# A hybrid RG-LRU and attention block: 64 rows of softmax sums for attentions 0 and 1, one 64-row product a head

### What is the reference?

```python
def rms_norm(x, g):
    xf = x.astype(jnp.float32)
    y = xf * lax.rsqrt(jnp.mean(xf * xf, axis=-1, keepdims=True) + EPS)
    return (y * g.astype(jnp.float32)).astype(x.dtype)
...
def mla(q_lat, kv_lat, k_rope_raw, positions, q_a_norm, w_q_b, kv_a_norm, w_kv_b):
    bsz, s, _ = q_lat.shape
    q = (rms_norm(q_lat, q_a_norm) @ w_q_b).reshape(bsz, s, MLA_HEADS, QK_NOPE_DIM + QK_ROPE_DIM)
    ...
    kv = (rms_norm(kv_lat, kv_a_norm) @ w_kv_b).reshape(bsz, s, MLA_HEADS, QK_NOPE_DIM + V_HEAD_DIM)
    k_nope, v = kv[..., :QK_NOPE_DIM], kv[..., QK_NOPE_DIM:]
    ...
        sc = (jnp.einsum('bqhd,bkhd->bhqk', qn, k_nope)
              + jnp.einsum('bqhd,bkd->bhqk', qp, k_pe)).astype(jnp.float32) * scale
        q_chunk = (blk * Q_BLOCK + jnp.arange(Q_BLOCK)) // CHUNK
        mask = key_chunk[None, :] <= q_chunk[:, None]
        sc = jnp.where(mask[None, None], sc, -1e30)
        p = jax.nn.softmax(sc, axis=-1).astype(v.dtype)
        return jnp.einsum('bhqk,bkhd->bqhd', p, v)
...
def reference(x, positions, ...):
        f = swiglu(rms_norm(h, g_ffn1_pre[l]), w_ffn1_gate[l], w_ffn1_up[l], w_ffn1_down[l])
        h = h + 0.5 * rms_norm(f, g_ffn1_post[l])
        m = hybrid_mixer(rms_norm(h, g_mix_pre[l]), ...)   # [RG-LRU | mla] @ w_out
        h = h + rms_norm(m, g_mix_post[l])
        f = swiglu(rms_norm(h, g_ffn2_pre[l]), w_ffn2_gate[l], w_ffn2_up[l], w_ffn2_down[l])
        h = h + 0.5 * rms_norm(f, g_ffn2_post[l])
```

### What does the change do?

For attentions 0 and 1 a pair's streamed values become [64 | 64 ones | 64], 192 columns instead of 160. The value product has 128 columns, 64 rows of values and 64 of sums. VectorE transposes 64 rows, and one product of 64 rows normalises the head; the two 64-row buffers lie in upper halves of RSQ and RSKV. The values of tiles 0 and 1 are stored twice: wide in a new DRAM tensor Ve (which attentions 0 and 1 read), and in the old form in Vd (which attentions 2 to 7 read), by two strided stores out of the wide buffer. Two memsets in pass 4 give the buffers their old layout of ones back. Some buffers move to make room.

```diff
--- before.py
+++ after.py
@@ -407,6 +407,7 @@
     KTd = dram("KTd", [NT, 8, 64, T], BF16)
     KRd = dram("KRd", [NT, 32, T], BF16)
     Vd = dram("Vd", [NT, 4, 128, 640], BF16)
+    Ve = dram("Ve", [2, 4, 128, 768], BF16)
     YLd = dram("YLd", [NT, 4, 128, T], BF16)
     x3, h13, h23, out3 = [t.rearrange("(c p) t -> p c t", p=128) for t in (xT, h1, h2, outT)]
 
@@ -483,8 +484,9 @@
         TBL = f32(92672, T)
         QM = [(f32(93696, T), f32(94720, T)), (f32(95744, T), f32(96768, T))]
         QTS = chunks16(97792, 4)
-        VS = [b16(99840, 640), b16(100480, 640)]
-        SQL = chunks16(101120, 5)
+        VS = [b16(99840, 640), b16(100608, 640)]
+        VE = [b16(99840, 768), b16(100608, 768)]
+        SQL = chunks16(101376, 5)
 
         KV0 = 40448
         KVN0 = 6656
@@ -493,9 +495,9 @@
         VV = [b16(KVP[b] + 4096, 2560).rearrange("p (s x) -> p s x", s=4) for b in range(NT)]
         ATT1 = 93696
         PAIR_Q = [b16(o, 1024).rearrange("p (h t) -> p h t", h=2) for o in (81408, 82432)]
-        UNITS = (48640, 50304, 51968, 85504)
+        UNITS = (48640, 50432, 52224, 85504)
         UNITS2 = (58880, 60544)
-        PT01 = [b16(o, T) for o in (53632, 54144, 30720, 31232)]
+        PT01 = [b16(o, T) for o in (54016, 30720, 31232, 31744)]
         PT2 = [b16(o, T) for o in (53760, 54272, 62208, 103936)]
 
         def unit_keys(a, p):
@@ -504,7 +506,7 @@
 
         def unit_values(a, p):
 
-            return b16((UNITS if a < 2 else UNITS2)[p] + 1024, 640).rearrange("p (s x) -> p s x", s=4)
+            return b16((UNITS if a < 2 else UNITS2)[p] + 1024, 768 if a < 2 else 640).rearrange("p (s x) -> p s x", s=4)
 
         def streamed(a, kc):
 
@@ -541,14 +543,21 @@
         def values_and_ones(a, kc, h):
 
             if streamed(a, kc):
-                return unit_values(a, unit_place(a, h // 2, kc // 4))[:, kc % 4, 64 * (h % 2):64 * (h % 2) + 96]
+                wide = 128 if a < 2 else 96
+                return unit_values(a, unit_place(a, h // 2, kc // 4))[:, kc % 4, 64 * (h % 2):64 * (h % 2) + wide]
             o = 640 * (kc % 4) + 160 * (h // 2) + 64 * (h % 2)
             return b16(KVP[kc // 4] + 4096 + o, 96)
 
-        def both_heads(V):
+        def both_heads(V, ones):
 
             ap = V[:, 0:64]
-            return bass.AP(ap.tensor, ap.offset, [[ROW, 128], [160, 4], [96, 2], [1, 64]])
+            return bass.AP(ap.tensor, ap.offset, [[ROW, 128], [128 + ones, 4], [64 + ones, 2], [1, 64]])
+
+        def values_stored(i, s):
+
+            return 16 * (2 * i + s // 2 + 2 * (2 * i + s // 2 if i < 2 else 4))
+
+        SUMS, INVERSE = RSQ[64:128, :], RSKV[64:128, :]
 
 
         d_vec, d_bd, d_pw, d_tbl = sem("d_vec"), sem("d_bd"), sem("d_pw"), sem("d_tbl")
@@ -927,7 +936,14 @@
                     if 36 <= v < 40:
                         s = v - 36
                         e.wait_ge(s_vo, 4 * i + s + 1)
-                        e.dma_start(out=Vd[i, s, :, :], in_=VS[s % 2]).then_inc(d_vs[s % 2], 16)
+                        if i < 2:
+                            e.dma_start(out=Ve[i, s, :, :], in_=VE[s % 2]).then_inc(d_vs[s % 2], 16)
+                            dst = Vd[i, s, :, :].rearrange("p (j x) -> p j x", j=4)
+                            src = VE[s % 2].rearrange("p (j x) -> p j x", j=4)
+                            e.dma_start(out=dst[:, :, 0:96], in_=src[:, :, 0:96]).then_inc(d_vs[s % 2], 16)
+                            e.dma_start(out=dst[:, :, 96:160], in_=src[:, :, 128:192]).then_inc(d_vs[s % 2], 16)
+                        else:
+                            e.dma_start(out=Vd[i, s, :, :], in_=VS[s % 2]).then_inc(d_vs[s % 2], 16)
                     if v >= 29 and (v - 29) % 6 == 0 and (v - 29) // 6 < 4:
                         c = (v - 29) // 6
                         e.wait_ge(s_yl, 4 * i + c + 1)
@@ -963,8 +979,8 @@
                     e.wait_ge(d_kts[0], 16 * 2 * (a + 1))
                     e.wait_ge(d_kts[1], 16 * 2 * (a + 1))
                     e.wait_ge(d_krs, 16 * (a + 1))
-                    e.wait_ge(d_vs[0], 16 * 2 * (a + 1))
-                    e.wait_ge(d_vs[1], 16 * 2 * (a + 1))
+                    e.wait_ge(d_vs[0], values_stored(a + 1, 0))
+                    e.wait_ge(d_vs[1], values_stored(a + 1, 0))
                     e.dma_start(out=KT[a][0:64, :, :], in_=KTd[a, :, :, :].rearrange("h p t -> p h t")).then_inc(d_kv[a], 16)
                     e.dma_start(out=KT[a][64:96, :, :], in_=KRd[a, :, :].unsqueeze(1).broadcast_to([32, 8, T])).then_inc(d_kv[a], 16)
                     if a > 2:
@@ -986,13 +1002,16 @@
                     if j == 0:
                         for b in (0, 1):
                             e.wait_ge(d_kts[b], 16 * 2 * (a + 1))
-                            e.wait_ge(d_vs[b], 16 * 2 * (a + 1))
+                            e.wait_ge(d_vs[b], values_stored(a + 1, 0))
                         e.wait_ge(d_krs, 16 * (a + 1))
                     if old is None:
                         e.dma_start(out=unit_keys(a, p)[96:100, :, :], in_=later[:, 0:1024].rearrange("p (h t) -> p h t", h=2)).then_inc(d_un[p], 16)
                     e.dma_start(out=unit_keys(a, p)[0:64, :, :], in_=KTd[t, 2 * j:2 * j + 2, :, :].rearrange("h p t -> p h t")).then_inc(d_un[p], 16)
                     e.dma_start(out=unit_keys(a, p)[64:96, :, :], in_=KRd[t, :, :].unsqueeze(1).broadcast_to([32, 2, T])).then_inc(d_un[p], 16)
-                    e.dma_start(out=unit_values(a, p), in_=Vd[t, :, :, 160 * j:160 * j + 160].rearrange("s p x -> p s x")).then_inc(d_un[p], 16)
+                    if a < 2:
+                        e.dma_start(out=unit_values(a, p), in_=Ve[t, :, :, 192 * j:192 * j + 192].rearrange("s p x -> p s x")).then_inc(d_un[p], 16)
+                    else:
+                        e.dma_start(out=unit_values(a, p), in_=Vd[t, :, :, 160 * j:160 * j + 160].rearrange("s p x -> p s x")).then_inc(d_un[p], 16)
 
                 def load_pair(a, j):
 
@@ -1189,7 +1208,7 @@
                     qlo = max(0, kc * 128 - a * T)
                     ps = take(("pv", a, h)) if kc == 0 else bank(("pv", a, h))
                     e.wait_ge(s_p, G + 1)
-                    e.matmul(ps[0:96, qlo:T], lhsT=values_and_ones(a, kc, h), rhs=pt(a, t)[:, qlo:T], start=kc == 0, stop=kc == nkc - 1).then_inc(s_pv, 1)
+                    e.matmul(ps[0:128 if a < 2 else 96, qlo:T], lhsT=values_and_ones(a, kc, h), rhs=pt(a, t)[:, qlo:T], start=kc == 0, stop=kc == nkc - 1).then_inc(s_pv, 1)
 
                 def attention(a, t):
                     if t < 32 * (a + 1):
@@ -1437,10 +1456,14 @@
                     if v == 24:
                         if i > 0:
                             e.wait_ge(s_qn, 3 * i)
+                        if i > 5:
+                            e.wait_ge(s_y, 8 * (i - 5))
                         rstd(("q", i), 384, RSQ)
                     if v == 26:
                         if i > 0:
                             e.wait_ge(s_kvn, 2 * i)
+                        if i > 5:
+                            e.wait_ge(s_y, 8 * (i - 5))
                         rstd(("kv", i), 256, RSKV)
                     if 27 <= v < 31:
                         for h in (2 * (v - 27), 2 * (v - 27) + 1):
@@ -1458,8 +1481,8 @@
                         s = v - 35
                         e.wait_ge(s_vp, 4 * i + s + 1)
                         if 2 * i + s // 2 > 0:
-                            e.wait_ge(d_vs[s % 2], 16 * (2 * i + s // 2))
-                        e.activation(out=both_heads(VS[s % 2]), in_=bank(("vp", i, s)).rearrange("p (j e d) -> p j e d", j=4, e=2), func=AF.Copy).then_inc(s_vo, 1)
+                            e.wait_ge(d_vs[s % 2], values_stored(i, s))
+                        e.activation(out=both_heads(VE[s % 2], 64) if i < 2 else both_heads(VS[s % 2], 32), in_=bank(("vp", i, s)).rearrange("p (j e d) -> p j e d", j=4, e=2), func=AF.Copy).then_inc(s_vo, 1)
                     for c in range(4):
                         lru_step(i, c, v - 18 - 6 * c)
 
@@ -1816,7 +1839,23 @@
                     elif h == 0 and a == 3:
                         e.wait_ge(s_ss, NORM[("kv", NT - 1)] + 1)
                         for b in (0, 1):
-                            e.wait_ge(d_vs[b], 16 * 2 * NT)
+                            e.wait_ge(d_vs[b], values_stored(NT, 0))
+                    if a < 2:
+                        Y, den, num = ym(a, h // 2), 64 * (1 - h % 2), 64 * (h % 2)
+                        first = SUMS.rearrange("p (b c) -> p b c", c=32)[:, :, 0:1]
+                        if h == 0:
+                            e.wait_ge(s_qn, 3 * (a + 6))
+                            e.wait_ge(s_kvn, 2 * (a + 6))
+                        e.transpose(out=SUMS, in_=ps[den:den + 64, :]).then_inc(s_vc, vc.tick())
+                        e.wait_ge(s_vc, vc.n)
+                        e.reciprocal(out=first, in_=first).then_inc(s_vc, vc.tick())
+                        e.wait_ge(s_vc, vc.n)
+                        if hh > 0:
```

(11 more changed lines are left out.)

### What does the profiler show before the change?

The page is one execution under the profiler, slowest core; times in us unless marked ns, Lnnn a source line. Parts: engine busy times, 40 slices in busy tenths (PEclk is TensorE's granted clock), DMA queues, the critical chain, the costliest instruction groups (busy, mean ns, idle before and its releaser), DMA issues.

```text
span 2970.3 us, 46893 instructions; the slowest of 8 cores (2949.5 to 2970.3 us)
## 1 busy us (share of the span) xinstructions
PE 2778.6 (94%) x12760; PEld 1267.1 (43%) x12760; DVE 1485.5 (50%) x2427; ACT 1787.6 (60%) x2950; POOL 325.5 (11%) x473
## 2 busy tenths in 40 slices
PE   7899999999999997888889999899999999999997
PEld 3344444444444443334334344444444444444443
DVE  4245656565655568468457535425325224414442
ACT  2235757666766665467467575674784785697321
POOL 1102111120202041042041000000000000000000
PEclk9999999999999999999999999999999999999998
DMA  9996666665666665767755645446336235324664
GB/s 175 210 264 187 186 177 193 171 199 163 194 173 192 189 191 156 190 175 173 204 151 164 213 119 184 141 123 210 93 125 203 85 105 181 115 70 135 194 215 142
DMA packets 180518, 499.66 MB, mean 168 GB/s; under 512 B 24012, under 2 KB 24268, under 8 KB 179192
## 3 DMA queue, kind: packets, MB, share of 16 engines
q1 hardware_dynamic: 153840, 399.62, 43.4%
q0 software_dynamic: 25856, 96.00, 15.5%
q10 hardware_dynamic: 576, 1.05, 0.1%
HBM read 455.70 MB, written 108.27 MB: 190 GB/s over the span
## 4 chain that ended last, share of the span: by engine, by line
PE 72%; DMA 9%; DVE 6%; ACT 5%; issue 5%; POOL 1%; ACTq 0%; DVEq 0%; SPq 0%; POOLq 0%
PE ps L1212 27%; PE ps L1227 18%; PE ps L1183 7%; PE ps L1192 7%; PE ps L1237 6%; PE ps L1310 3%; DMA AR<-gu 2%; DMA AR<-dn 2%; PE ps L1153 1%; DMA AR<-h 1%; PE ps L1285 1%; DVE AR L1671 1%; ACT L1336 1%; DMA AR<-Vd 1%; DMA AR<-dn1b 1%
## 5 line engine op out<-in xcount | busy, mean ns | idle before, releaser
L1212 PE MATMUL ps<-AR 128*128 128x512 bf16 x5632 | 1357.8, 382 | 68.4 <-DVE AR L1856 31.8
L1212 PEld LDWEIGHTS ps<-AR 128*128 128x128 bf16 x5632 | 548.3, 98 | 724.3 <-issue 116.2
L1227 PE MATMUL ps<-AR 128*128 128x512 bf16 x2816 | 718.7, 381 | 15.9 <-DMA AR<-dn1b 8.8
L1394 ACT ACTIVATE AR<-ps 128x512 bf16<-128x512 f32 (+3 forms) x1152 | 623.2, 566 | 159.4 <-PE ps L1183 117.8
L1183 PE MATMUL ps<-AR 96*128 96x512 bf16 (+4 forms) x1152 | 422.1, 366 | 49.3 <-ACT AR L1394 32.4
L1192 PE MATMUL ps<-AR 128*96 128x512 bf16 (+3 forms) x1152 | 420.2, 365 | 4.8 <-DVE AR L1832 4.5
L1227 PEld LDWEIGHTS ps<-AR 128*128 128x128 bf16 x2816 | 274.7, 98 | 334.1 <-issue 29.7
L1856 DVE SCALAR_TENSOR_TENSOR AR<-AR,ps 128x512 f32<-128x512 f32 x198 | 135.8, 686 | 406.7 <-ACT AR L1511 405.5
L1349 ACT ACTIVATE AR<-ps 128x512 f32<-128x512 f32 x192 | 113.8, 593 | 227.5 <-PE ps L1227 110.3
L1511 ACT ACTIVATE AR<-ps 128x512 f32<-128x512 f32 x198 | 117.7, 594 | 201.7 <-PE ps L1212 194.6
L1852 DVE TENSOR_TENSOR AR<-AR,ps 128x512 bf16<-128x512 f32 x154 | 105.4, 686 | 254.8 <-ACT AR L1509 145.5
(11 more groups left out here) (140 smaller groups left out, 2232.3 us busy)
## 6 DMA issues: line engine op xcount, KB each, us to landing
AR<-gu2b SPq DMA_DIRECT2D x176, 512.0 KB, 4.0
AR<-gu1b SPq DMA_DIRECT2D x132, 512.0 KB, 4.8
AR<-dn2b SPq DMA_DIRECT2D x128, 352.0 KB, 3.0
AR<-dn1b SPq DMA_DIRECT2D x112, 352.0 KB, 4.0
h<-AR SPq DMA_DIRECT2D x128, 256.0 KB, 4.8
AR<-h SPq DMA_DIRECT2D x128, 256.0 KB, 4.4
AR<-xT SPq DMA_DIRECT2D x116, 256.0 KB, 5.9
AR<-woutb SPq DMA_DIRECT2D x32, 512.0 KB, 4.4
```

The costliest lines, as they stand in the source:

```text
L1212: ins = e.matmul(ps, lhsT=Wv[:, o:o + 128], rhs=XN[kc], start=kc == 0, stop=kc == 7)
L1227: ins = e.matmul(ps, lhsT=Wv[:, o:o + 128], rhs=HID[j], start=j == 0, stop=j == 21)
L1394: e.activation(out=pt(a, t)[:, qlo:T], in_=ps[:, qlo:T], func=AF.Exp, scale=SCALE).then_inc(s_p, 1)
```

### What were the times without the change?

| what | value |
|---|---|
| median of 3 runs | 2977.02 us |
| lowest to highest | 2974.67 to 2980.8 us |
| the profiled execution | 2972.41 us, span 2970.3 us |
| granted TensorE clock, by core | 0.984 to 0.989 |
| TensorE matmul busy | 2778.6 us, 94% of the span |
| VectorE busy | 1485.5 us, 50% |
| ScalarE busy | 1787.6 us, 60% |
| GpSimd busy | 325.5 us, 11% |

### What happened to the run time?

The edit hardly moved the run time (-0.27%).

| | before | after |
|---|---|---|
| median | 2976.49 us (6 runs) | 2967.16 us (6 runs) |
| lowest | 2974.39 us | 2965.22 us |
| profiled span, slowest core | 2970.3 us | 2963.7 us |
| VectorE busy | 1485.5 us | 1475.9 us |
| GpSimd busy | 325.5 us | 337.5 us |

The ratio of after to before is 0.9973, with a 95% interval of 0.9961 to 0.9986: 0.27% faster, about 8 us. Executions that ran slow as a whole, most of them with the cores of one die at a visibly lower clock than the others, are left out of all ratios here (one of the six before, at 3042.25 us, which still counts in the median of the table).

The account below looks back on a forecast made before the run. The prediction took VectorE, not TensorE, to set the pace where the change acts, attention 0, with attention 1 milder. It summed 2977 - 8 + 1 to near 2970 us, range 2962 to 2980.

Parts of the forecast that it names:

- VectorE sets the pace in attention 0, so 5 of 5.6 us show: Attention 0: VectorE's queue is saturated; 8 x 0.70 = 5.6 us removed, about 5 of it on the path.
- A 64-row form costs what a 32-row form costs: VectorE per head: 64-row forms taken at the 32-row price, since a 128x512 operation costs 0.69 us like 32 rows.
- Attention 1 shows half, 2.5 us: Attention 1, milder: VectorE 44.99 and TensorE 50.93 of 60 us; another 5.6 us removed, about half seen, 2.5 us.
- The long wait of 4.9 us stays: The longest single wait, 4.9 us, was expected to stay, since only one head stands ahead of it.
- Wider weight loads give 0.5 us: Value products: 128-column loads at 98 ns against 127, 96 times, at most 2.8 us, mostly hidden; counted 0.5 us.
- The second form of the values costs 0.5 to 1 us: Tiles 0 and 1: sixteen more stores, two memsets, a fifth more bytes per streamed values load; 0.5 to 1 us.
- the other side: Small-piece stores delay ScalarE's values buffer and starve the weight ring, ending near 2985 us; chance of slower 0.08.
- 8,192 small packets: Within the slower case: packets behind which the weight ring starves, a microsecond or two for each of eight stores.

### Why was the prediction right in its sign and cause, and where its terms were off?

The change lets VectorE normalise a head of attentions 0 and 1 with one 64-row product instead of two 32-row ones. The prediction was 2970 us, a gain of 7 us; measured were 2967.16 us and a gain of about 8 (ratio 0.9973, interval 0.9961 to 0.9986). The sign and the main cause were right; that the size fitted so well was in part luck, as its terms below show.

**The main cause.** The gain comes from the 16 products, 0.69 us each, that VectorE no longer does. With these products put back into the changed kernel it took 1.0012 times the time before (0.9998 to 1.0025). With one of the two products of each head left out of the old kernel (32 of the head's 64 rows are then never normalised), and nothing else of the change, the attention stretches shrank as they do with the change: 71.9 to 67.2 us and 75.5 to 71.1 us, against 67.3 and 71.2 us. Of the rest of the change nothing was seen to give time. (Attention 0 and 1 are the stretches of nine FFN steps in which TensorE also does the attention of tiles 0 and 1. They are measured between the products in which VectorE makes the FFN's hidden tiles, as a mean of the 8 cores.)

**"VectorE sets the pace in attention 0, so 5 of 5.6 us show": right.** The queue was not without gaps, VectorE was busy 86% of the stretch, but TensorE stood waiting for it. The stretch fell from 71.9 to 67.3 us (67.0 in a second profile). TensorE's waits for VectorE fell from 15.3 to 10.8 us (mean of 8 cores). On core 2 in the old kernel TensorE was busy 53.36 of 71.68 us and VectorE 61.40, and taking 5.72 us of VectorE's work took 5.42 us off the stretch.

**"A 64-row form costs what a 32-row form costs": right.** Transposes took 713 and 707 ns at 32 rows and 715 and 708 ns at 64; the product 687 and 689 ns. The Trainium skill, page "VectorE: DVE Perf Modes", section "Why `tensor_reduce` can't reduce along partition axis", says that the engine streams along the free dimension and that its 128 partition lanes are independent pipelines. The trace agrees: twice the rows at the same 512 columns took 715 ns against 713.

**"Attention 1 shows half, 2.5 us": under-sized.** It gave 4.3 us (3.6 in a second profile). The forecast took what TensorE waits for VectorE and left out what such a wait can do to the clock. In the old kernel TensorE waits in this stretch 0.9 us for a hidden product and, a few us later, 2.2 us for a normalised head. On seven of the eight cores a spell at the low level followed. TensorE's waits on core 4, and the windows around the second (the granted clock is the third number from the end; 0.50 is 1.2 of 2.4 GHz):

```profile
PE ps L1192 <- DVE AR L1832: 2.2, 1, 2.2
PE ps L1212 <- DVE AR L1856: 0.9, 1, 0.9
...
1343.00:1345.00 2.00, 0.21 (x1) 0.00 (x0) 1.88 (x3) 0.85 (x2) 0.00 (x0) 1.00 1.03 196
1345.00:1347.00 2.00, 1.63 (x6) 0.72 (x7) 1.80 (x5) 0.15 (x1) 0.00 (x0) 0.82 0.56 210
1347.00:1349.00 2.00, 2.00 (x6) 0.76 (x5) 1.80 (x4) 1.04 (x2) 0.00 (x0) 0.50 0.31 44
```

After the change one wait of 1.5 us is left at that place, and no core has a low spell there. The whole stretch before, on core 4 with such a spell and on core 5, which has the same two waits and no spell:

```profile
1320.90:1396.36 75.46, 65.72 (x307) 30.23 (x305) 61.40 (x99) 57.44 (x104) 16.79 (x28) 0.98 0.59 163
```

```profile
1330.14:1404.16 74.02, 64.18 (x306) 29.84 (x306) 61.68 (x99) 57.71 (x106) 16.80 (x28) 1.00 0.62 165
```

After the change, the wait and the stretch on core 4, and the stretch on core 2, the one core with a spell (at another place):

```profile
PE ps L1211 <- DVE AR L1857: 1.5, 1, 1.5
...
1329.08:1399.97 70.89, 62.48 (x297) 28.21 (x301) 55.82 (x92) 57.21 (x103) 16.76 (x28) 1.00 0.63 173
```

```profile
1329.05:1401.46 72.41, 64.34 (x297) 28.66 (x301) 55.75 (x92) 57.31 (x103) 16.76 (x28) 0.98 0.64 170
```

So one spell costs about 1.5 us (75.5 against 74.0 before, 72.4 against 71.0 after), and at an equal clock the stretch became 3.0 us shorter. The remaining 1.3 us of the 4.3 came from the clock: eight spells on the eight cores before (core 5 had none, core 6 two), one after. That part is not certain to come. A second profile of the changed kernel has a spell on four of eight cores, and there the gain was 3.6 us. With the products put back two of eight cores stayed at 1.00.

Of the 3.0 us only 1.5 are seen as waits of TensorE for VectorE (3.0 before, 1.5 after, mean of 8 cores). The stretch ends with a product of VectorE, and TensorE loaded 301 weights in it on most cores where it had loaded 305, as it was less far ahead; how much of the rest that explains was not measured.

**"The long wait of 4.9 us stays": nearly.** It fell to 4.1 us, by about the one product of 0.69 us ahead of it, and the low clock of this stretch stayed: 0.93 before and 0.91 after on core 2.

**"Wider weight loads give 0.5 us": nothing was seen.** 128-column loads took 102 ns against 124 ns for 96 columns. With them alone in the old kernel the time was 0.9993 of before (0.9982 to 1.0005), and neither attention stretch was shorter by more than 0.2 us. That 2.1 us of shorter loads leave no trace fits loads that lie under matmuls, as the forecast said of most of them. The Trainium skill, page "TensorE: Matmul & The Clock Gate", section "Weight-path perf modes — Fast Weight Load (FWL) and DoubleRow", says that the fast load needs the full 128 columns and a type other than fp32. The bf16 loads here agree: 102 ns for 128 columns, 124 ns for 96.

**"The second form of the values costs 0.5 to 1 us": 1.2 to 1.6 us in passes 2 to 4.** The way in which it costs was the one given for the other side, only much smaller. The forecast's 8,192 small packets do not appear: the page of the profile counts 180518 packets before and 181287 after, and the strided stores land in 4.0 and 3.8 us. What costs is a buffer, at step 8 of passes 2 and 3 (0.4 and 0.6 us, mean of 8 cores); another 0.3 us at the start of pass 4 was not traced. GpSimd waits for a product of VectorE and then issues the stores of two slices at once. Three stores a slice stand where one stood, and the third slice's copy on ScalarE needs the first buffer back. GpSimd's timeline of the kernel after on core 0, and ScalarE's at the same place (start, us, instruction, idle time before it):

```profile
323.56 0.54 POOL L940 DMA_DIRECT2D Ve<-AR  x1
324.09 0.77 POOL L943 DMA_DIRECT2D Vd<-AR  x1
324.73 0.87 POOL L944 DMA_DIRECT2D Vd<-AR  x1
...
326.44 0.60 ACT L1532 ACTIVATE AR<-ps 128x512 f32<-128x512 f32 x1 [1.70 <-PE ps L1231]
327.71 0.60 ACT L1485 ACTIVATE AR<-ps 128x512 bf16<-128x512 f32 x1 [0.68 <-DMA Vd<-AR]
```

Before the change the same copy started 0.49 us after the line above it and waited for nothing:

```profile
326.47 0.60 ACT L1509 ACTIVATE AR<-ps 128x512 f32<-128x512 f32 x1 [1.70 <-PE ps L1212]
326.96 0.59 ACT L1462 ACTIVATE AR<-ps 128x512 bf16<-128x512 f32 x1
```

ScalarE hands the 0.7 us on to TensorE, whose wait for the next gate there grew from 1.0 to 1.8 us on that core. In the old kernel ScalarE waits for no such store on any core; after the change it does on all eight, 0.1 to 0.7 us in pass 2 and 0.5 us in pass 3. With the two strided stores replaced by one contiguous one this loss was 0.1 us; with the two stores added to the old kernel it was 1.1 us. Whether the number of stores or their strides hold the buffer longer, these two kernels do not tell apart.

**The sum.** By the steps of the FFN, mean of 8 cores: lost 1.2 us in passes 2 to 4, gained 4.6 over attention 0 and 4.3 over attention 1, and given back about 1.5 us right behind attention 0. There the four profiles with fewer products took 58.3 to 59.1 us for nine steps that took 57.6 before. TensorE, which now came earlier, waited longer for blocks of weights: 0.1 us before and 1.0 us after, mean of 8 cores (0.5 in the second profile). On core 2 such a wait went from 0.8 to 1.5 us:

```profile
PE ps L1212 <- DMA AR<-gu1b: 0.8, 1, 0.8
```

```profile
PE ps L1231 <- DMA AR<-gu1b: 1.5, 1, 1.5
```

These waits cover 0.9 of the 1.5 us given back; no run changed the transfer of weights, and the rest is open. About 6 us remain. The last hidden product came 5.8 us earlier as a mean, but single cores lay between 18.4 us earlier and 14.0 us later, so that it bears the sum out only roughly. The other 2 us up to the timed 8 lie inside the interval of the ratio (4 to 12 us).

The forecast of 7 came near because its errors cancelled. Attention 1 was sized too small by about 2 us, 1.3 of them a matter of the clock. Against that, attention 0 and the stores were off by some 0.5 us each, the 0.5 us for weight loads was not seen, and the 1.5 us given back were left out. The forecast's other way, stores so slow that the kernel ends near 2985 us, did not come: the buffer waits are the ones that it named, but of 0.1 to 0.7 us and not of one or two.

### What carries over to other kernels?

Price a change on a helper engine by the stretches in which others wait for it, not by its share of the span: here 50% over the run stood for 86% over attention 0 (61.40 of 71.68 us), and of 5.7 us of work 4.6 came out (4.9 in a second profile). Where a wait is followed by a low clock, compare cores with and without the low spell before saying what a shorter wait is worth. Before splitting or merging row blocks, see if the engine charges by rows at all: here 64 rows cost what 32 cost. Extra stores out of a double buffer cost here by when the buffer comes back, not by a slow landing; look at the engine that refills it.

### What did the runs show of the hardware?

A shorter wait can also keep TensorE's clock up, but not surely. In the four profiled kernels whose VectorE did the 32-row products twice a head (before, products put back, wide weights alone, values stored twice), attention 1 has waits of 0.8 to 0.9 and 2.2 to 2.3 us on all 32 cores, and on 20 of the 32 a spell at a granted clock of 0.50 began within some 2 us of the end of the second. In the four profiles with one product a head one wait of 1.5 us is left at that place, and none of the 32 cores has a spell there; 11 of them have one some 10 us further on, where TensorE waits 2.1 to 2.3 us for ScalarE. The strided stores in pieces of 192 and 128 bytes landed as fast as contiguous ones (medians on core 2 of the kernel after: 4.0 and 3.8 us, against 4.0 us for the contiguous stores of the later tiles' values), but GpSimd took 0.76 and 0.85 us to issue one, against 0.54 us for a contiguous one in the kernel before.
